# A decoder layer in FP32R: two groups of seven block products in the first FFN unit, and a third in each strip of the first down part

**Trace summary.** How to read it: one execution, slowest core, us unless ns; L and a number is a source line. 1 busy time by engine, 2 the same in 40 slices (tenths; PEclk the granted TensorE clock), 3 DMA queues, 4 the chain that set the end, 5 groups by cost and what they waited for, 6 DMA issues and landing times.

```text
span 1453.3 us, 19000 instructions
## 1 busy us (share of the span) xinstructions
PE 1435.4 (99%) x6726; PEld 1200.3 (83%) x6726; DVE 1124.5 (77%) x1363; ACT 762.5 (52%) x954; POOL 61.4 (4%) x90
## 2 busy tenths in 40 slices
PE   8999999999999999999999999999999999999997
PEld 6888888888888888888888888888888888888786
DVE  6976776668655566767799999688999999978764
ACT  7544444544454554556455555445655556544644
POOL 3021001100111000000000000000000000000000
PEclk9999999999999999999999999999999999999999
DMA  7666565565655566776566677456766666756851
GB/s 212 202 189 173 160 216 174 174 174 174 183 165 174 174 203 211 237 247 240 178 199 219 228 250 241 164 171 217 233 216 198 189 219 234 261 159 233 275 188 58
DMA packets 183681, 291.16 MB, mean 200 GB/s; under 512 B 18808, under 2 KB 67888, under 8 KB 183344
## 3 DMA queue, kind: packets, MB, share of 16 engines
q1 hardware_dynamic: 177776, 284.15, 61.4%
q10 hardware_dynamic: 5824, 5.94, 1.3%
HBM read 275.87 MB, written 2.11 MB: 191 GB/s over the span
## 4 chain that ended last, share of the span: by engine, by line
PE 93%; DVE 2%; ACT 1%; DMA 1%; POOL 1%; ACTq 1%; issue 1%; DVEq 0%; POOLq 0%
PE acc L1833 26%; PE acc L1809 16%; PE acc L1838 13%; PE acc L1814 8%; PE acc L1688 8%; PE acc L1697 4%; PE side L1964 3%; PE side L1961 2%; PE side L1962 2%; PE acc L1961 2%; PE acc L1962 2%; PE acc L1964 2%; PE side L1809 1%; PE side L1814 1%; ACTq L288 1%
## 5 line engine op out<-in xcount | busy, mean ns | idle before, releaser
L1341 DVE TENSOR_TENSOR l_ring<-w_ring,h_ring 128x1024 fp32r<-128x1024 f32 x340 | 404.8, 1220 | 68.1 <-ACT h_ring L789 60.9
L1008 DVE TENSOR_TENSOR ls<-ws,hs 128x1024 fp32r<-128x1024 f32 x216 | 262.2, 1235 | 160.2 <-ACT hs L572 156.3
L572 ACT ACTIVATE hs<-ws 128x1024 fp32r<-128x1024 f32 x216 | 225.5, 1057 | 269.8 <-PE acc L1814 114.4
L789 ACT ACTIVATE h_ring<-w_ring 128x1024 fp32r<-128x1024 f32 x260 | 268.6, 1055 | 159.5 <-PE acc L1838 127.4
L1833 PE MATMUL acc<-h_ring,xg 128*128 128x512 f32 x1152 | 284.8, 389 | 1.3 <-ACT h_ring L789 1.3
L1833 PEld LDWEIGHTS acc<-h_ring,xg 128*128 128x128 f32 x1152 | 216.1, 188 | 46.9 <-ACT h_ring L789 1.3
L1809 PE MATMUL acc<-hs,hn 128*128 128x512 f32 (+1 forms) x704 | 171.9, 387 | 0.0
L1838 PE MATMUL acc<-l_ring,xg 128*128 128x512 f32 x576 | 153.9, 389 | 0.0
L1809 PEld LDWEIGHTS acc<-hs,hn 128*128 128x128 f32 x704 | 127.1, 188 | 24.2
L807 ACT ACTIVATE h_ring<-w_ring 128x1024 fp32r<-128x1024 f32 x80 | 84.8, 1062 | 113.1 <-DVE w_ring L1380 50.5
L1688 PE MATMUL acc<-hn,hs 128*128 128x512 f32 x560 | 139.5, 393 | 1.0 <-DVE hn L1048 0.7
(11 more groups left out here) (306 smaller groups left out, 1696.7 us busy)
## 6 DMA issues: line engine op xcount, KB each, us to landing
ws<-in_w_in SPq DMA_DIRECT2D x152, 512.0 KB, 4.4
w_ring<-in_w_ffn_gate SPq DMA_DIRECT2D x88, 512.0 KB, 5.6
w_ring<-in_w_ffn_up SPq DMA_DIRECT2D x88, 512.0 KB, 4.5
w_ring<-in_w_ffn_down SPq DMA_DIRECT2D x88, 512.0 KB, 5.9
ws<-in_w_out SPq DMA_DIRECT2D x32, 512.0 KB, 5.0
w_ring<-in_w_ple_gate SPq DMA_DIRECT2D x32, 512.0 KB, 4.2
t_cols<-t_rows SPq DMA_DIRECT2D x264, 32.0 KB, 2.1
ws<-in_w_o_b SPq DMA_DIRECT2D x16, 512.0 KB, 4.0
```

What stands on the lines that cost most here:

```text
L572: act.activation(hs[:, j, :], ws[:, j, :], ACT.Copy).then_inc(h_split, 1)
L789: act.activation(h_ring[:, i % H_SLOTS, :], w_ring[:, j, :], ACT.Copy).then_inc(h_split, 1)
L1008: dve.tensor_tensor(ls[:, j, :], ws[:, j, :], hs[:, j, :].bitcast(F32), ALU.subtract).then_inc(l_split, 1)
L1341: dve.tensor_tensor(l_ring[:, j, :], w_ring[:, j, :], h_ring[:, i % H_SLOTS, :].bitcast(F32), ALU.subtract).then_inc(l_split, 1)
```

**Timings so far.**

| | before |
|---|---|
| median of 3 runs (lowest to highest) | 1455.09 us (1453.88 to 1455.24) |
| profiled execution: time, span | 1455.06 us, 1453.3 us |
| granted TensorE clock, mean | 0.998 |
| TensorE busy | 1435.4 us, 99% |
| VectorE busy | 1124.5 us, 77% |
| ScalarE busy | 762.5 us, 52% |
| chain that ended last | PE 93%, DVE 2%, ACT 1%, DMA 1% |
| HBM traffic | 191 GB/s over the span |

**Reference program.**

```
# one layer, x is 256 tokens x 2048, D_FF = 5632; attention before this part
x = x + mixed @ w_out
h = rmsnorm(x, g_ffn)
x = x + (silu(h @ w_ffn_gate) * (h @ w_ffn_up)) @ w_ffn_down
h = rmsnorm(x, g_ple)
x = x + sigmoid(h @ w_ple_gate) * (p @ w_ple_proj)
return rmsnorm(x, g_final)
```

**Patch.** Unit 0 gets two groups, at places 6 and 12 of the ring's order; its eviction becomes that of the other units, and its order of pieces is new. The sums of activation blocks for it (x_sum) are made by VectorE in the last quarter of the output projection. Each strip of the first down part gets a third group, at place 17; its pieces are reordered, and the sums of its activations come later, with an own tile (xd_more) for the third group. At the start of the last projection the small transfers go to SyncE, and ScalarE and VectorE do the root and the split of the last tiles in another order.

```diff
-BLOCKS_AT = (4, 10, 16)
-PLAIN, MIXED = 2 * K_CH, 2 * K_CH + 2 * GROUPS
+FIRST_AT, BLOCKS_AT = (6, 12), (4, 10, 16)
+FIRST, MIXED = 2 * K_CH + 2 * len(FIRST_AT), 2 * K_CH + 2 * GROUPS
-DOWN_GROUPS = (2, 3)
-DOWN_AT = ((6, 12), (6, 12, 18))
+DOWN_GROUPS = (3, 3)
+DOWN_AT = ((6, 12, 17), (6, 12, 18))
-UP_FROM = 8
+UP_FROM = (5, 8)
+XS_OF = (2, 4)
...
 # SyncE: unit 0, and the start of the last projection
-        for c in range(K_CH):
-            load_gate(c, 0, c)
+        for c in range(2, 6):
+            load_gate(c - 2, 0, c)
+        load_up(4, 0, 2)
+        load_up(5, 0, 3)
+        load_gate(6, 0, 0)
+        load_up(7, 0, 0)
+        load_up(10, 0, 4)
+        load_up(11, 0, 5)
         move_quads(sp, T_FF - 1, 0)
-        for c in range(K_CH):
-            load_up(K_CH + c, 0, c)
+        load_gate(12, 0, 1)
+        load_up(13, 0, 1)
+        move_quads(sp, T_FF - 1, 1)
...
             if at == PLE_CH + 4:
                 move_quads(sp, T_PLE + N_WIDE - 1, 0)
+                move_quads(sp, T_PLE + N_WIDE - 1, 1)
...
 # ScalarE, first strip of the first down part
+                    if half == 0 and m == 0:
+                        act.wait_ge(ff_ready, HALF)
+                        act.activation(xd_more[:, 0, :, :, :], d_sum[:, 2, :, :, :], ACT.Copy).then_inc(xs_high, 1)
...
 # ScalarE, start of the last projection
-                piece_highs(i + 4, 2)
-                move_quads(act, T_PLE + N_WIDE - 1, 1)
-                piece_highs(i + 6, 2)
-                new_high(1, 3)
                 squares(1, 3)
                 act.dma_start(g_out[:, :], g_final.partition_broadcast(P)).then_inc(g_out_loaded, 16)
+                piece_highs(i + 4, 3)
                 root(1)
+                piece_highs(i + 7, 2)
+                new_high(1, 3)
+                piece_highs(i + 9, 6)
...
 # VectorE, output projection
-            split_chunks(C_OUT + 8 * n + 4, 4)
+            if n < N_WIDE - 1:
+                split_chunks(C_OUT + 8 * n + 4, 4)
+            else:
+                split_chunks(C_OUT + 8 * n + 4, 2)
+                sum_parts(x_sum[:, :, :, :, :], xg, GROUPS)
+                block_sums_0_2(x_sum[:, :, :, :, :])
+                block_sums_1_3(x_sum[:, :, :, :, :])
+                split_chunks(C_OUT + 8 * n + 6, 2)
...
 # VectorE, unit 0
+        def first_lows():
+
+            sums_1_3(FIRST_AT[0])
+            piece_low(4)
+            sum_2(FIRST_AT[0])
+            piece_low(5)
+            sum_4(FIRST_AT[0])
+            dve.wait_ge(xs_high, 1)
+            dve.tensor_tensor(xs[:, 1, :, :, :], x_sum[:, :, :, :, :], xs[:, 0, :, :, :].bitcast(F32), ALU.subtract).then_inc(xs_ready, 1)
+            raw_low(FIRST_AT[0])
+            summed_low(FIRST_AT[0])
+            row_sums(0)
+            sums_1_3(FIRST_AT[1])
+            piece_low(10)
+            sum_2(FIRST_AT[1])
+            piece_low(11)
+            inverse(0)
+            sum_4(FIRST_AT[1])
+            raw_low(FIRST_AT[1])
+            new_low(0, 3)
+            summed_low(FIRST_AT[1])
+            dve.wait_ge(rms_ready, 1)
+            dve.wait_ge(xg_ready, KT)
+            piece_lows(16, 4)
...
 # VectorE, sums of the down part's activations, made in units 1, 2, 3 before
-            if u == LAST_UNITS[half] - 3:
+            if u == LAST_UNITS[half] - 2:
...
-            elif u == LAST_UNITS[half] - 2:
+            elif u == LAST_UNITS[half] - 1:
                 block_sums_0_2(d)
-            elif u == LAST_UNITS[half] - 1:
                 block_sums_1_3(d)
...
 # TensorE, unit 0
-        for c in range(K_CH):
-            pe.wait_ge(xg_ready, KW * (c + 1))
-            piece_by_token(c, tiles_of_chunk(c), xg, gate_banks, whole if c == 0 else going, c == K_CH - 1)
+        pe.wait_ge(xg_ready, 12)
+        gate_chunk(0, 2, first=True)
+        for c in range(3, 6):
+            gate_chunk(c - 2, c)
         pe.wait_ge(x_new, 4)
-        for c in range(K_CH):
-            piece_by_token(K_CH + c, tiles_of_chunk(c), xg, up_banks, whole if c == 0 else going, c == K_CH - 1)
+        up_chunk(4, 2, first=True)
+        up_chunk(5, 3)
+        block_products(0, 0)
+        up_chunk(10, 4)
+        up_chunk(11, 5)
+        block_products(0, 1)
+        pe.wait_ge(xg_ready, KT)
+        gate_chunk(16, 6)
+        gate_chunk(17, 7, last=True)
+        up_chunk(18, 6)
+        up_chunk(19, 7, last=True)
...
 # TensorE, a strip of a down part; down_chunk waits for the tiles of its chunk where m is 0
             for e in range(6):
                 down_chunk(i + e, half, m, groups + e, gate_banks, whole if e == 0 else going, False)
             strip_products(half, m, 0)
             down_chunk(i + 10, half, m, groups + 6, gate_banks, going, False)
-            down_chunk(i + 11, half, m, groups + 7, gate_banks, going, False)
-            strip_products(half, m, 1)
+            if half == 0:
+                down_chunk(i + 11, half, m, groups, up_banks, second, False)
+                strip_products(half, m, 1)
+                down_chunk(i + 16, half, m, groups + 1, up_banks, going, False)
+            else:
+                down_chunk(i + 11, half, m, groups + 7, gate_banks, going, False)
+                strip_products(half, m, 1)
...
+            strip_products(half, m, 2)
+            for e in range(UP_FROM[half]):
+                c = DOWN_CH[half] - UP_FROM[half] + e
+                down_chunk(end - UP_FROM[half] + e, half, m, c, up_banks, going, e == UP_FROM[half] - 1)
```

More of the change, by code:

```diff
@@ L75 @@
 GROUPS = 3
-BLOCKS_AT = (4, 10, 16)
-PLAIN, MIXED = 2 * K_CH, 2 * K_CH + 2 * GROUPS
+FIRST_AT, BLOCKS_AT = (6, 12), (4, 10, 16)
+FIRST, MIXED = 2 * K_CH + 2 * len(FIRST_AT), 2 * K_CH + 2 * GROUPS
 DOWN_CH = tuple(2 * units for units in HALVES)
-DOWN_GROUPS = (2, 3)
-DOWN_AT = ((6, 12), (6, 12, 18))
+DOWN_GROUPS = (3, 3)
+DOWN_AT = ((6, 12, 17), (6, 12, 18))
 STRIPS = tuple(2 * (DOWN_CH[half] + DOWN_GROUPS[half]) for half in range(2))
-UP_FROM = 8
-I_DOWN_0 = PLAIN + MIXED * (HALF - 1)
+UP_FROM = (5, 8)
+XS_OF = (2, 4)
+I_DOWN_0 = FIRST + MIXED * (HALF - 1)
 I_REST = I_DOWN_0 + 2 * STRIPS[0]
@@ L93, in unit_at @@
         return 0
-    return PLAIN + MIXED * (u - 1) if u < HALF else I_REST + MIXED * (u - HALF)
+    return FIRST + MIXED * (u - 1) if u < HALF else I_REST + MIXED * (u - HALF)
 def strips_at(half, m):
@@ L101, in groups_of_units, with unit_end @@
 def groups_of_units(first, last):
-    return [unit_at(u) + at for u in range(first, last) for at in BLOCKS_AT]
+    return [unit_at(u) + at for u in range(first, last) for at in (BLOCKS_AT if u else FIRST_AT)]
 def groups_of_strips(half):
     return [strips_at(half, m) + at for m in range(2) for at in DOWN_AT[half]]
-GROUP_AT = groups_of_units(1, HALF) + groups_of_strips(0) + groups_of_units(HALF, N_FFN) + groups_of_strips(1)
+GROUP_AT = groups_of_units(0, HALF) + groups_of_strips(0) + groups_of_units(HALF, N_FFN) + groups_of_strips(1)
+def unit_end(u):
+    return unit_at(u) + (MIXED if u else FIRST)
 SUMS_BEFORE = {at: 3 * n for n, at in enumerate(GROUP_AT)}
@@ L188, in hybrid_layer @@
     xs = sb("xs", 96, [2, GROUPS, 2, 2, P], F32R)
-    xd_high = sb("xd_high", 68, [DOWN_GROUPS[0], 2, 2, P], F32R)
-    xd_low = sb("xd_low", 92, [DOWN_GROUPS[0], 2, 2, P], F32R)
+    xd_high = sb("xd_high", 68, [2, 2, 2, P], F32R)
+    xd_low = sb("xd_low", 92, [2, 2, 2, P], F32R)
+    xd_more = sb("xd_more", 184, [2, 2, 2, P], F32R)
     d_sum = sb("d_sum", 198, [GROUPS, 2, 2, P])
@@ L224, in hybrid_layer @@
     mix_a = sb("mix_a", 188, [2, WIDE])
-    silu_g = sb("silu_g", 188, [2, WIDE])
     sq = sb("sq", 188, [2, WIDE])
@@ L455, in load_strips @@
             load_down(i + 10, half, n, groups + 6)
-            load_down(i + 11, half, n, groups + 7)
+            load_down(i + 11, half, n + 1 - half, (groups, groups + 7)[half])
             load_down(i + 12, half, n, 1)
@@ L462, in load_strips @@
                 move_quads(sp, T_PLE + 1, 0)
-            up = groups
-            if half == 1:
+            if half == 0:
+                load_down(i + 16, half, n + 1, groups + 1)
+            else:
                 load_down(i + 16, half, n, 11)
-                load_down(i + 17, half, n + 1, up)
+                load_down(i + 17, half, n + 1, groups)
                 if m == 1:
                     move_quads(sp, T_PLE + 1, 1)
[L469 to L473, removed]
-        for c in range(K_CH):
-            load_gate(c, 0, c)
-        move_quads(sp, T_FF - 1, 0)
-        for c in range(K_CH):
-            load_up(K_CH + c, 0, c)
+            load_down(i + DOWN_AT[half][2], half, n, 2)
+            load_down(i + DOWN_AT[half][2] + 1, half, n + 1, 2)
+            for e in range(UP_FROM[half]):
+                load_down(i + STRIPS[half] - UP_FROM[half] + e, half, n + 1, DOWN_CH[half] - UP_FROM[half] + e)
+        for c in range(2, 6):
[6 more added lines that the diff above has]
+        load_up(11, 0, 5)
+        move_quads(sp, T_FF - 1, 0)
+        load_gate(12, 0, 1)
+        load_up(13, 0, 1)
```

(214 more changed lines are left out.)

1 line of the change is left out of this document (removed).

**After the run.** New time over old: 1.0034, so close to no change.

| | before | after |
|---|---|---|
| median of 9 runs (lowest to highest) | 1454.00 us (1453.53 to 1455.62) | 1459.24 us (1457.98 to 1460.40) |
| ratio after to before, 95% interval | | 1.0034 (1.0026 to 1.0043) |
| profiled execution: time, span | 1455.06 us, 1453.3 us | 1457.98 us, 1456.1 us |
| granted TensorE clock, mean | 0.998 | 0.997 |

The change makes the kernel 5.2 us slower by the medians. The two profiled executions are only 2.9 us apart: that of the kernel before lies 1.1 us above its median, and that of the kernel after is the fastest of the nine, 1.3 us under its median.

What follows compares the result with a forecast made beforehand. TensorE was taken as the bound, running matmuls back to back from 653 us; -2.7 (matmuls) + 4.1 (wait) - 0.8 (last projection) + 0.2 (VectorE) = +0.8 us, so 1455.9 us, between 1453.2 and 1458.2 us.

Steps and rivals of the forecast that it cites:

- The wait itself: First strip of the first down part: the sixth piece, chunk 8, leaves TensorE idle from about 876.4 to 880.5 us.
- 4.1 us back: TensorE's idle time before chunk 8 in that strip, entered in the sum as +4.1 us.
- more work on VectorE may cost 0.2 us: In units 2 and 3 and the shorter strips, more VectorE work was put at +0.2 us.
- 12 matmuls fewer at 0.227 us: Four new groups, two in unit 0 and one in each first-down-part strip, were to save 2.7 us.
- The forecast's way to a slower kernel: VectorE late in unit 0 or strips: TensorE waits another 3 us, 1458.9 us; slower by over 0.2% had chance 0.14.
- 0.8 us was forecast of the gaps: Start of the last projection: moving ScalarE's eight transfers to SyncE was to gain 0.8 us of 1.3.

**Why the prediction was wrong.**

**The forecast was +0.8 us; measured were +5.2 us. The main cause is a wait of TensorE for the last unit's tiles in the first strip of the first down part, with the half clock behind it: 5.9 us by the trace of the changed kernel.** With three groups in a strip in place of two, the plain pieces begin one chunk later, so the sixth piece became chunk 8, whose tiles come from the unit that has just ended. With that piece moved behind the first group, and an up piece in its place, the changed kernel took 1452.09 us, against 1459.24. With chunks 7 and 8 exchanged in the kernel before, and no other change, it went from 1454.3 to 1461.2 us. So the order of the pieces makes the loss, and the new groups don't.

**The wait itself was read rightly.** The forecast said 4.1 us of idle time, from VectorE's low part of these tiles ending at 880.5 us and the piece due at 876.4. The piece was 4.14 us late. It works because the path up to this low part is the same before and after, only 1.2 us earlier as a whole, as the piece is. On ScalarE the tiles' high part stands behind eight small transfers, which it issues for 5.29 us, and three high parts; on VectorE the low part stands behind four others in a queue without a pause. The Trainium skill, "TensorE: Matmul & The Clock Gate", in the section on architectural detail, says that the queues of ScalarE and VectorE are strictly first in, first out; the trace agrees: the tiles' low part began at 878.07 us, when the two low parts ahead of it were done, though the high part it needs had ended at 877.5.

**The first step that failed: the idle time was taken as the whole price, "4.1 us back".** The sum had no term for the clock. In the trace the granted clock was 1.00 up to about 879.5 us, then 0.50 up to about 882.9, after 4.1 us without a matmul; the twelve matmuls behind the gap took 4.44 us instead of 2.72, so 1.7 us more, and the whole term was 5.9 us. In the kernel before with the two chunks exchanged the same gap was followed by twelve matmuls in 5.22 us, 2.5 us more. There the clock was at 0.50 from 878.9 to 885.8 us, and the matmuls began at 880.62. The Trainium skill, "TensorE: Matmul & The Clock Gate", in Part 1, tells of two levels, 1.2 GHz for an idle array and 2.4 GHz for a busy one, and says that the moment of the transition differs from run to run. The traces agree with the levels, 0.50 and 1.00 of 2.4 GHz; the two prices of one gap fit the second statement but don't show it, since they come from two kernels, one trace each.

**The second step that failed: "more work on VectorE may cost 0.2 us".** It cost 1.7 us. A product with a sum of weight blocks ends with a matmul on the sum's low part, which VectorE writes; TensorE loses 2.0 us waiting for it in units 2, 3, 8 and 9, against 0.27 us before. VectorE was busy 39.0 of 40 us from 740 to 780 us before the change. The change puts all four steps of the down part's block sums (2.2 us, each on half as many elements again in the first half) in one unit, right ahead of low parts that TensorE waits for. With these steps spread over three units again, on top of the moved chunk, the kernel took 1450.61 us where it had taken 1452.09, and the places in units 3 and 9 were gone from the trace. The forecast also named only units 2 and 3 and the shorter strips; the moved steps stand in the second half too.

**What was right.** 12 matmuls fewer at 0.227 us, 2.7 us: unit 0 alone went from 43.52 to 42.16 us, two times three matmuls. The forecast's way to a slower kernel was that VectorE would be late in unit 0, or in the strips with five up pieces in place of eight behind which each eviction is hidden; no trace shows it. At the start of the last projection 0.8 us was forecast of the gaps and 1.2 came (0.7 us lost there against 1.9); done alone in the kernel before, this step gave 1453.85 against 1454.3 us, which its interval does not tell from nothing.

**The sum again**, by the traces, from the start of unit 0 on: -2.7 (matmuls) + 5.9 (wait and clock) + 1.7 (sums on VectorE) - 1.2 (last projection) = +3.7 us. That closes: from there to the last matmul the trace after is 3.75 us longer. But unit 0 begins at 652.46 us where it began at 653.37, and 0.8 of these 0.9 us are there by 44 us, long before any work that the change touches. The other two traces with the changed unit 0 begin it at 652.2 and 652.3 us, the other two without at 653.1 and 653.4, so it goes with the change; its cause is open. Together this makes +2.8 us, the difference of the two spans.

The medians are 5.2 us apart (+3.8 to +6.3 by the interval of the ratio), and the 2.4 us between are not settled. They are the 1.1 us by which the profiled execution before lies above its median and the 1.3 us by which the one after lies under its own. The clock's price was seen at 1.7 and at 2.5 us for one gap, so other runs after may have paid more for it; no trace of those runs is at hand. Without the wait the sum is -2.2 us. The kernel with chunk 8 moved is 2.0 us shorter from unit 0 on by its trace, and 3.1 in the whole span; that its median lies 2.2 us under the median before is no proof of the sum, as the earlier start of unit 0 is not in it.

**What to carry to other kernels.**

When a schedule changes how many pieces are taken out at the front, look at which data the piece at each fixed place now needs, and who makes them last: here one index moved by one and touched tiles that were 4 us from ready. Give an idle gap of TensorE of this length a second term for the matmuls behind it at the half clock: for 4.1 us of idle time it was 1.7 us in one kernel and 2.5 in another. On an engine that is 97% busy, put extra steps one by one where its queue has room, not all together ahead of work that others wait for.

**What the runs showed of the hardware.**

The same gap of 4.14 us in the matmuls, at the same place in two kernels, cost 1.7 us and 2.5 us behind it. In both the clock was still granted in full when the gap began. It fell to half 0.1 us after the gap's end in one and 1.7 us before it in the other, and came back 3.5 and 5.1 us after the matmuls had begun again. In both traces the price is about half of the time in which matmuls ran at the half clock (3.4 and 5.1 us). None of the shorter gaps (0.7 us in units 3 and 9, 0.6 and 1.0 us at the last projection) shows a fall in the granted clock.
